# Gate stage of a recurrent mixer: which gates use whole operands, who lowers the others, and the first pair's order

## The edit

Gates 0 to 3 use whole operands; 12 units of gate weights are split where there were 14. VectorE lowers all gate weights and the tiles of gates, keys and receptances, in one fixed order with four mixes or four tiles between two weights; GpSimd keeps two memsets and the eight tiles of the values. The token differences get memory of their own. For the first pair the order of the projections becomes decay, gain, keys, receptances, norm, values, bonus, and the lowering of the next pair's key weights moves behind its features.

```diff
+GATES_WHOLE = 4
+def rw_order(q):
+    return (R_W, R_A, R_K, R_R, R_KK, R_V, R_BONUS) if q == 0 else range(len(RW_OUTS))
...
+        dx = [sq[:, t, :] for t in range(6)] + [area(7 * DT * T2 + t * T2, T2) for t in range(2)]
-        xg = dx = area(taken[0], DT, T2)
+        xg = area(taken[0], DT, T2)
...
-        unit_start += [rw_block + i * UB for i in range(2, GATES_FIRST)]
+        unit_start += [rw_block + i * UB for i in range(GATES_WHOLE, GATES_FIRST)]
...
-                project_split(xg_hi, xg_lo, DT, "u_lo_ready" if g == 2 else None, 2 * DT, T=T2)
+                if g < GATES_WHOLE:
+                    project(lambda k: xg[:, k, :], DT, T2)
+                else:
+                    project_split(xg_hi, xg_lo, DT, "u_lo_ready" if g == GATES_WHOLE else None, 2 * DT, T=T2)
...
-            split_hi(ffn_end + 2)
+            split_hi(ffn_end + HALVES)
...
-                split_hi(ffn_end + g + 2)
-                if g >= 8:
-                    round_x(3)
+                split_hi(ffn_end + max(HALVES, g))
+                if g in (8, 9, 10, 11, 13, 14):
+                    round_x(4)
...
+            take_until(2)
+            exponentials(0)
             take_until(10)
             split_rw(1, R_K)
-            exponentials(0)
...
-            lower_gate_weights(1)
-            dve.wait_ge(S("rw_u"), DT)
-            dve.wait_ge(S("proj_done"), n0 + DT + 2)
-            dve.wait_ge(S("u_lo_ready"), 3 * DT)
-            V_.tensor_scalar(dx[:, :, 0:1], u[:, :, 0:1], -1.0, None, ALU.mult)
-            link(V_.tensor_tensor(dx[:, :, 1:], u[:, :, 0:T2 - 1], u[:, :, 1:], ALU.subtract))
-            for t in range(DT):
-                mix(xs_wa[0], 4, t)
-                mix(xs_wa[1], 5, t)
-                if t == 2:
-                    lower_gate_weights(3)
-            lower_gate_weights(5)
-            for t in range(DT):
-                mix(xs[:, 0], 1, t)
-            lower_gate_weights(7)
-            for t in range(DT):
-                mix(xs[:, 1], 0, t)
-            lower_gate_weights(9)
+            dve.wait_ge(S("lerped"), DT)
+            for t in range(DT):
+                lower_x(xg_lo[:, t, :], xg[:, t, :], xg_hi[:, t, :], t + 1)
+            lower_gate_weights(0)
+            for a, diff in ((0, sq[:, 0:6, :]), (6, area(7 * DT * T2, 2, T2))):
+                some = slice(a, a + diff.shape[1])
+                V_.tensor_scalar(diff[:, :, 0:1], u[:, some, 0:1], -1.0, None, ALU.mult)
+                ins = V_.tensor_tensor(diff[:, :, 1:], u[:, some, 0:T2 - 1], u[:, some, 1:], ALU.subtract)
+            link(ins)
+            for n in range(4):
+                lower_gate_weights(1 + n)
+                for t in (2 * n, 2 * n + 1):
+                    mix(xs_wa[0], 4, t)
+                    mix(xs_wa[1], 5, t)
+            for n in range(2):
+                lower_gate_weights(5 + n)
+                for t in range(4 * n, 4 * n + 4):
+                    mix(xs[:, 0], 1, t)
+            for n in range(2):
+                lower_gate_weights(7 + n)
+                for t in range(4 * n, 4 * n + 4):
+                    mix(xs[:, 1], 0, t)
+            for n in range(2):
+                lower_gate_weights(9 + n)
+                for t in range(4 * n, 4 * n + 4):
+                    lower_x(x_lo[:, 0, t, :], xs[:, 0, t, :], x_hi[:, 0, t, :], DT + t + 1)
             dve.wait_ge(S("proj_done"), n0 + DT + GATES_FIRST + 1)
-            for t in range(DT):
-                mix(xs[:, 2], 2, t)
-            lower_gate_weights(11)
-            lower_gate_weights(13)
-            both[0] = rw_pairs
...
+            for n in range(2):
+                lower_gate_weights(11 + n)
+                for t in range(4 * n, 4 * n + 4):
+                    mix(xs[:, 2], 2, t)
+            for n in range(2):
+                lower_gate_weights(13 + n)
+                for t in range(4 * n, 4 * n + 4):
+                    lower_x(x_lo[:, 1, t, :], xs[:, 1, t, :], x_hi[:, 1, t, :], 2 * DT + t + 1)
...
             for part in (feats_sums, feats_middle, feats_decay, feats_gain, feats_key, feats_decayed_key, feats_bonus):
                 part(0)
-            lower_rw(1, R_K)
             feats_norm(0, 0)
             feats_norm(0, 1)
             feats_unit(0)
             feats_last(0)
+            lower_rw(1, R_K)
...
-            split_lo(pool, nc.gpsimd, ffn_end, "w_lo_even")
-            for t in range(DT):
-                lower_tile(xg_lo[:, t, :], xg[:, t, :], xg_hi[:, t, :], t + 1, "u_lo_ready")
...
-            for i in range(2, PAIRS - 2, 2):
-                split_lo(pool, nc.gpsimd, ffn_end + i, "w_lo_even")
-                for n in range(*{8: (0, 4), 10: (4, 9), 12: (9, 16)}.get(i, (0,))):
-                    lower_tile(x_lo[:, x, t, :], xs[:, x, t, :], x_hi[:, x, t, :], DT + n + 1, "u_lo_ready")
+            for t in range(DT):
+                nc.gpsimd.tensor_tensor(x_lo[:, 2, t, :], xs[:, 2, t, :], x_hi[:, 2, t, :].bitcast(F32), ALU.subtract)\
+                    .then_inc(S("prod_split"), 1)
```

More of the change, by code:

```diff
@@ L145, in outs_at, with rw_at @@
     q, r = divmod(n, sum(RW_OUTS))
-    return len(RW_OUTS) * q + sum(1 for i in range(len(RW_OUTS)) if sum(RW_OUTS[:i + 1]) <= r)
+    sizes = [RW_OUTS[j] for j in rw_order(q)]
+    return len(RW_OUTS) * q + sum(1 for i in range(len(sizes)) if sum(sizes[:i + 1]) <= r)
+def rw_order(q):
+    return (R_W, R_A, R_K, R_R, R_KK, R_V, R_BONUS) if q == 0 else range(len(RW_OUTS))
+def rw_at(q, j):
+    return len(RW_OUTS) * q + list(rw_order(q)).index(j)
 CONV_FROM = (8, 0, 16)
@@ L556, in build @@
         rw_block = ffn_block + ffn_units * UB
-        unit_start += [rw_block + i * UB for i in range(2, GATES_FIRST)]
+        unit_start += [rw_block + i * UB for i in range(GATES_WHOLE, GATES_FIRST)]
         unit_start += [rw_block + (i + 1) * UB for i in range(GATES_FIRST, PAIRS + 3 * PAIRS)]
-        rw_pairs, rw_end = ffn_end + PAIRS - 2, len(unit_start)
+        rw_pairs, rw_end = ffn_end + PAIRS - GATES_WHOLE, len(unit_start)
         assert rw_block % CB == 0 and HALF_RING[0] * CB > rw_block and rw_end % 2 == 0
@@ L985, in fill @@
                     q, k = divmod(filled[0], sum(RW_OUTS))
-                    j = 0
-                    while k >= RW_OUTS[j]:
+                    for j in rw_order(q):
+                        if k < RW_OUTS[j]:
+                            break
                         k -= RW_OUTS[j]
-                        j += 1
                     if q == 0 and j in (R_K, R_R):
@@ L1667, in _, with square_key @@
                 take(yo[:, g, :], ACT.Silu, n=T2)
-                split_hi(ffn_end + g + 2)
-                if g >= 8:
-                    round_x(3)
+                split_hi(ffn_end + max(HALVES, g))
+                if g in (8, 9, 10, 11, 13, 14):
+                    round_x(4)
             took = [0]
+            def square_key(q):
+                act.wait_ge(S("proj_taken"), taken_n[0] - (q > 0))
+                nc.scalar.activation(kk2, gin[:, q % 2, 2, :], ACT.Square, scale=V("rwkv_k_k_2", q)).then_inc(S("rw_kk2"), 1)
             def take_rwkv(q, j):
@@ L1684, in take_rwkv @@
                     take(gin[:, q % 2, 2, :], n=T2)
+                    if q == 0:
+                        square_key(q)
                 elif j in (R_W, R_A):
@@ L1688, in take_rwkv @@
                     take(gin[:, q % 2, i, :], ACT.Tanh, n=T2, bias=half_bias[:, i * PAIRS + q:i * PAIRS + q + 1], scale=0.5)
-                    if j == R_W:
-                        act.wait_ge(S("proj_taken"), taken_n[0] - 1)
-                        nc.scalar.activation(kk2, gin[:, q % 2, 2, :], ACT.Square, scale=V("rwkv_k_k_2", q)).then_inc(S("rw_kk2"), 1)
+                    if j == R_W and q > 0:
+                        square_key(q)
                 elif j == R_KK:
@@ L1705, in take_until @@
                 while took[0] < outs_at(n):
-                    take_rwkv(*divmod(took[0], len(RW_OUTS)))
+                    q, i = divmod(took[0], len(RW_OUTS))
+                    take_rwkv(q, rw_order(q)[i])
                     took[0] += 1
@@ L2237, in mix, with lower_x @@
             def mix(dst, row, t):
-                V_.scalar_tensor_tensor(out=dst[:, t, :], in0=dx[:, t, :], scalar=V("rwkv_mu_2", row * DT + t),
+                V_.scalar_tensor_tensor(out=dst[:, t, :], in0=dx[t], scalar=V("rwkv_mu_2", row * DT + t),
                                         in1=u[:, t, :], op0=ALU.mult, op1=ALU.add).then_inc(S("lerped"), 1)
+            def lower_x(out, whole, hi, n):
+                dve.wait_ge(S("u_hi_ready"), 2 * DT + n)
+                V_.tensor_tensor(out, whole, hi.bitcast(F32), ALU.subtract).then_inc(S("u_lo_ready"), 1)
             def lower_gate_weights(i):
-                split_lo(dve, V_, ffn_end + i, "w_lo_odd")
+                split_both(ffn_end + i + 1)
             def final_root():
@@ L2271, in _ @@
-            lower_gate_weights(5)
-            for t in range(DT):
-                mix(xs[:, 0], 1, t)
-            lower_gate_weights(7)
```

(40 more changed lines are left out.)

## The program it belongs to

```python
x_prev = jnp.pad(x, ((0, 0), (1, 0), (0, 0)))[:, :-1]
dx = x_prev - x
h = jnp.concatenate([x, dx], axis=-1) @ concatenate([w_in, mu_cols * w_in])
r, k, v, g, w_lo, a_lo = jnp.split(h, ...)      # g: 2048 wide, 16 tiles of 128
w = -jax.nn.softplus(-(w0 + jnp.tanh(w_lo) @ w2)) - 0.5
a = jax.nn.sigmoid(a0 + a_lo @ a2)
kk = k * k_k;  kk = kk / norm(kk);  k = k * (1 + (a - 1) * k_a)
decay = jnp.exp(-jnp.exp(w))
y = _wkv7_scan(r, decay, k, v, -kk, kk * a)
y = (group_norm(y) + bonus) * jax.nn.silu(g)
```

## Baseline

| | |
|---|---|
| time, median of 3 (lowest, highest) | 1672.29 us (1670.27, 1677.07) |
| profiled execution: its time, its span | 1669.64 us, 1667.8 us |
| busy PE, DVE, ACT, POOL | 95%, 58%, 50%, 8% |
| granted TensorE clock, mean | 0.98 |
| granted clock at 670 to 683, 690 to 711, 739 to 760 us | 0.74, 0.84, 0.92 |
| L964, whole gates 0 and 1 | start 673.21 us |
| L694 to L696 on xg_hi, xg_lo: split gates | 683.3 to 739 us |
| whole products of L678, 480 records | 111.1 us busy, 0.231 us a record |
| first pair, VectorE: first and last feature | starts at 743.96 us, 753.87 us |
| L1041, the first Gram products | 755.09 us |

### Its profile

How to read it: one execution, slowest core, us unless ns; L and a number is a source line. 1 busy time by engine, 2 the same in 40 slices (tenths; PEclk the granted TensorE clock), 3 DMA queues, 4 the chain that set the end, 5 groups by cost and what they waited for, 6 DMA issues and landing times.

```text
span 1667.8 us, 27103 instructions
## 1 busy us (share of the span) xinstructions
PE 1578.4 (95%) x10682; PEld 1357.9 (81%) x10682; DVE 968.3 (58%) x1842; ACT 828.7 (50%) x2040; POOL 137.9 (8%) x76
## 2 busy tenths in 40 slices
PE   5999899999989999788999999999999989999997
PEld 5698777887889999686898898888888865778775
DVE  3257476445268865967677767777772035655501
ACT  4164444454157764465666666666652125444310
POOL 2144000000000000450000000000000001122100
PEclk8999999999999999899999999999999999999989
DMA  8364222122445555041111111111012433332210
GB/s 316 107 248 143 95 102 101 51 76 76 142 154 185 177 185 177 19 151 51 52 52 51 52 51 52 52 52 43 35 52 76 156 125 123 102 101 77 76 51 26
DMA packets 26158, 167.38 MB, mean 100 GB/s; under 512 B 3632, under 2 KB 6064, under 8 KB 6448
## 3 DMA queue, kind: packets, MB, share of 16 engines
q1 hardware_dynamic: 24848, 164.53, 28.5%
q10 hardware_dynamic: 1184, 1.11, 0.2%
HBM read 164.58 MB, written 1.05 MB: 99 GB/s over the span
## 4 chain that ended last, share of the span: by engine, by line
PE 83%; DVE 8%; ACT 5%; issue 2%; DMA 1%; POOL 0%; DVEq 0%; SPq 0%; ACTq 0%; POOLq 0%
PE bank L694 8%; PE bank L678 8%; PE bank L695 8%; PE bank L696 8%; PE bank L1028 4%; PE bank L1011 3%; PE bank L832 3%; PE bank L778 3%; PE bank L1178 3%; PE bank L1162 3%; PE bank L708 3%; PE bank L1041 2%; PE bank L1013 2%; PE bank L1012 2%; PE bank L717 2%
## 5 line engine op out<-in xcount | busy, mean ns | idle before, releaser
L610 DVE TENSOR_TENSOR w_lo<-ring,w_hi 128x1024 fp32r<-128x1024 f32 x102 | 128.2, 1259 | 119.3 <-ACT w_hi L1358 118.6
L1358 ACT ACTIVATE w_hi<-ring 128x1024 fp32r<-128x1024 f32 x138 | 145.4, 1056 | 76.0 <-PE bank L696 49.3
L610 POOL TENSOR_TENSOR w_lo<-ring,w_hi 128x1024 fp32r<-128x1024 f32 x36 | 93.5, 2598 | 914.6 <-ACT w_hi L1358 914.6
L694 PE MATMUL bank<-u_hi,w_hi 128*128 128x256 f32 (+1 forms) x480 | 137.6, 287 | 6.4 <-DVE u_lo L2187 6.1
L1326 ACT ACTIVATE arena<-bank 128x272 f32<-128x272 f32 (+2 forms) x161 | 65.5, 409 | 148.8 <-PE bank L696 72.8
L696 PE MATMUL bank<-u_hi,w_lo 128*128 128x256 f32 (+1 forms) x480 | 137.5, 287 | 0.0
L695 PE MATMUL bank<-u_lo,w_hi 128*128 128x256 f32 (+1 forms) x480 | 137.2, 286 | 0.0
L1011 PE MATMUL bank<-x_hi,w_hi_rw 128*128 128x272 f32 x384 | 135.2, 352 | 1.2 <-issue 1.2
L678 PE MATMUL bank<-arena,ring 128*128 128x272 f32 (+1 forms) x480 | 111.1, 391 | 2.1 <-ACT arena L1326 0.9
L1013 PE MATMUL bank<-x_hi,ring_lo 128*128 128x272 f32 x384 | 110.7, 288 | 0.0
L1012 PE MATMUL bank<-x_lo,w_hi_rw 128*128 128x272 f32 x384 | 110.7, 288 | 0.0
(11 more groups left out here) (443 smaller groups left out, 4179.7 us busy)
## 6 DMA issues: line engine op xcount, KB each, us to landing
ring<-wstream SPq DMA_DIRECT2D x151, 1024.0 KB, 4.9
con<-consts SPq DMA_DIRECT2D x1, 2520.0 KB, 15.4
h<-xT SPq DMA_DIRECT2D x1, 1024.0 KB, 6.2
arena<-wlora ACTq DMA_DIRECT2D x1, 1024.0 KB, 5.1
outT<-h SPq DMA_DIRECT2D x2, 512.0 KB, 2.9
arena<-decays SPq DMA_DIRECT2D x2, 384.0 KB, 5.6
arena<-decays SPq DMA_DIRECT2D x1, 256.0 KB, 5.8
vec<-vecs SPq DMA_DIRECT2D x1, 252.5 KB, 5.9
```

Source lines behind the costliest of these rows:

```text
L610: ops.tensor_tensor(lo, whole, hi.bitcast(F32), ALU.subtract).then_inc(S(signal), 1)
L694: nc.tensor.matmul(b[:, 0:T], hi, x_hi[:, k, :], start=k == 0, stop=False)
L1358: nc.scalar.activation(hi, whole, ACT.Copy).then_inc(S("w_hi_ready"), 1)
```

## A guess before measuring

In the gate stage TensorE could run back to back at 3.0 us a gate but waits for lowered operands; 3 + 6 + 4 - 1.4 - 1.5 = about 10 us, taken as 10.8: 1661.5 us, range 1656 to 1667.5.

## Timing with the edit

| | median of the runs (lowest, highest) | runs |
|---|---|---|
| before | 1672.95 us (1670.27, 1677.07) | 6 |
| with the change | 1666.78 us (1666.61, 1670.69) | 6 |

What follows compares the result with a forecast made beforehand.

Steps and rivals of the forecast that it cites:

- sooner start of the first gate: Start of the gate stage: with GpSimd silent the first operand tile takes about 0.5 us, not 2.37; 3 us gained.
- waits in the gates (6 + 4), less 1.4 for two more whole gates: Split gates: one 7.68 us wait shrinks by 6 us, other waits by about 4; two whole gates add 1.4 us.
- GpSimd's last eight tiles (last gate to features): End of the gate stage: GpSimd's last eight tiles beside VectorE cost 1 to 2 us, entered as 1.5.
- new order of the first pair (length of the features): First pair's features: decay starts near 732 us instead of 743.96, last product ends near 742 instead of 753.87; reordering unpriced.
- The sum of VectorE's queue: Gate stage from 681 us: VectorE's weights, mixes, tile lowerings and differences sum to about 47 us, within TensorE's 3.0 a gate.
- The two whole gates: Gates 2 and 3 whole: 1.4 us more TensorE work, in exchange VectorE and ScalarE gain a lead of two gates.
- the shift: Scan behind the stage: bound by TensorE, so it keeps the time gained in the stage.

Runs made afterwards that it cites:

- first look: The changed kernel's first profiled execution, nothing further altered: 1670.69 us.
- second look: The changed kernel profiled once more, nothing further altered, a single execution: 1665.56 us.

## Looking back

### Why the prediction missed the size

The forecast was 1661.5 us, 10.8 us less; the medians fell by 6.2 us (3 to 8), to 1666.78 us: 0.33% less, where 0.65% was forecast. The stage that was changed, from the last add of the down projection to the first turned Gram product of the first pair, fell from 97.0 us to 89.0 us in one profile and 90.3 us in a second: 8.0 and 6.7 us. The direction and the main mechanism held. The size did not.

| term of the forecast | forecast | first look | second look |
|---|---|---|---|
| sooner start of the first gate | 3 | 1.9 | 1.9 |
| waits in the gates (6 + 4), less 1.4 for two more whole gates | 8.6 | 9.1 | 7.8 |
| GpSimd's last eight tiles (last gate to features) | -1.5 | -2.8 | -2.8 |
| new order of the first pair (length of the features) | 0 | -1.8 | -1.8 |
| clock of the first Gram products | 0 | +1.6 | +1.6 |
| the stage | 10.1 | 8.0 | 6.7 |

- **The main cause of the gain is that GpSimd stays silent while VectorE works.** With only the old division of labour put back (GpSimd lowering six weights and 24 tiles) the kernel took 1671.55 us against 1671.66 us of before, and the stage 93.7 us instead of 89.0 or 90.3: 4.7 or 3.4 of the 8.0 or 6.7 us. A VectorE operation took 2.36 us beside a GpSimd weight of 2.34 us, and 0.49 us without it.
- **The other 3.3 us come of the rest of the change together (two more whole gates, four mixes between two weights where there were six to ten, the first pair's order), and count only where GpSimd is busy.** With GpSimd's old share they bring the last gate 7.5 us sooner (74.7 to 67.2 us), of which the stage keeps 3.3. With GpSimd silent, the old rhythm of the mixes alone cost nothing (stage 88.7 us), and going back to two whole gates gained 2.7 us (86.3 against 89.0). No run had GpSimd's silence with two whole gates and the old rhythm at once, so what silence is worth with nothing else changed is not shown.
- **The first step that failed: "less 1 to 2 us for GpSimd's last eight tiles".** They cost VectorE 4.4 us (mixes 2.15, a weight 0.56, four tiles 1.72), and the features came 9.4 us behind the last gate instead of 6.6. So they started 8.2 us sooner (6.9 in the second look) and not 12, though the gates ended 11.0 us sooner (9.7). With the eight tiles on VectorE the features started 5.7 us behind the last gate. The stage gained only 0.6 us of it against the look with the same gates, as the Gram products then met half clock.
- **The second: the first pair's new order stood in the forecast without a price.** The forecast kept the features' length (decay near 732, last product near 742 us). The order made them longer, 10.7 us instead of 8.9, as VectorE then waits three times for ScalarE (1.46, 0.78 and 1.21 us). With the old order put back alone they took 8.9 us again and the stage 88.5 us instead of 90.3; the median, 1666.61 us, does not show the difference.
- **The start was put too high:** 3 us, of which 1.9 came. The first operand did fall from 2.37 to 0.50 us, as said. Whether the first two gates then end 2.6 or 1.2 us sooner goes with the clock at their start.
- **The waits for weights in the gates went, as forecast.** TensorE's 3.25 and 3.01 us for lowered weights and the gate of 5.8 us at half clock are gone.
- **The sum of VectorE's queue left waits out.** It was forecast at 47 us and took 59.2 us (680.95 to 740.11): 49.8 us busy, 4.4 of them beside GpSimd, and most of the rest waits for ScalarE's high halves.
- **One part of the gain was luck.** Before, TensorE stood 3.01 us for the last feature and the Gram products behind met half clock; with the change it stood 1.06 and 1.97 us in the two looks, and they ran at full clock. Nobody forecast these 1.6 us, and without them the stage would have fallen by 6.4 or 5.1 us.
- **The two whole gates were priced at 1.4 us and cost more by the profiles:** 1.3 us at the last gate, 2.7 us at the end of the stage. The whole kernel took 1663.99 us without them; the intervals still overlap.
- **The number said was 10.8 us, though the parts add up to 10.1;** no reason was given for the other 0.7.
- **From the stage to the end the forecast kept the shift, and it is kept through the scan:** the pairs take 486.0 us in both. What lies between 8.0 or 6.7 us and the medians' 6.2 is within their interval. The later stretch took 43.7 us in one execution of the changed kernel and 39.8 in another, 39.5 and 39.7 in the two of before. Whether the new arrival time meets the long form there more often than the old one was not settled: of the eight profiles of the changed kernel and those derived from it four show 43.2 us and more, four 39.5 to 41.1.

### What to carry to other kernels

When an engine's operations take twice their time or more in some rows, look at what GpSimd runs at that moment before counting who is busy: an idle GpSimd can be worth more than its help, here 6 tiles of weights and 24 of operands. A helper's price is the time that it adds to the other's queue, where that queue is on the path; count every operation it meets, not a share. Price every part of a change by itself, a mere reordering too: the one here cost 1.8 us of its stage. And read two profiles by stretches between the same instructions: the spans of these two executions differ by +1.1 us where the medians differ by -6.2.

### What the runs showed of the hardware

- A VectorE operation that started within 0.4 us behind a GpSimd weight lowering ended just behind it, whatever its own size: it took 2.36 us for 271 columns and 2.35 us for 6 columns beside weights of 2.34 and 2.65 us, and 0.49 and 0.17 us without. Beside a run of short GpSimd tiles (eight in 8.78 us) a pair of mixes took 1.95 us, where four alone take 1.74; the rows look like the two taking turns.
- After a wait of 3 us TensorE's clock may be at 0.50 for the next stretch or stay full: the gate behind a wait of 3.25 us took 5.8 us at half clock (1.2 GHz), and the one behind a wait of 3.01 us ran at 1.00 throughout 730 to 734 us. The Trainium skill, "TensorE: Matmul & The Clock Gate", section "What's actually happening", says that the clock is gated between these two levels by how busy TensorE has been. The rows show both levels; why the one wait was followed by the lower and the other not, they do not show.
- Ahead of the first Gram products the outcome went with the wait in all ten profiles. In four TensorE stood 3.0 us, and the way from the features' end to the first turned product took 6.8 us (8.2 in one); in six it stood 0.8 to 2.0 us, and it took 5.2 us.
- Identical code took 39.5 to 43.7 us in the later stretch, at a mean granted clock of 0.84 where it took 43.2 us and more and of 0.91 to 0.96 where it took less. A difference of 4 us between two single executions of this kernel says nothing about a change.
